# Where the weight tiles of a third branch are split into halves, and which engine makes one merged half

**Trace summary.** The page is one execution under the profiler, slowest core; times in us unless marked ns, Lnnn a source line. Parts: engine busy times, 40 slices in busy tenths (PEclk is TensorE's granted clock), DMA queues, the critical chain, the costliest instruction groups (busy, mean ns, idle before and its releaser), DMA issues.

```text
span 2668.9 us, 39364 instructions
## 1 busy us (share of the span) xinstructions
PE 2510.2 (94%) x16497; PEld 1443.4 (54%) x16734; DVE 1459.6 (55%) x2250; ACT 1038.0 (39%) x1665; POOL 720.9 (27%) x968
## 2 busy tenths in 40 slices
PE   5989998999999998899989999989999998999999
PEld 3566655555555585467554444735644444844444
DVE  4469855554322226788664432479966774533341
ACT  3457743323321114677443321333352233533230
POOL 0210000537777753300040000015354552011100
PEclk8999999999999999999999999999999999999999
DMA  6520023455532221300135532232212323233340
GB/s 242 175 76 18 2 80 131 158 179 189 191 132 87 88 72 51 114 17 2 48 111 190 181 119 95 77 103 77 74 56 95 103 95 102 65 94 95 99 154 32
DMA packets 205616, 271.43 MB, mean 102 GB/s; under 512 B 10047, under 2 KB 181438, under 8 KB 196222
## 3 DMA queue, kind: packets, MB, share of 16 engines
q1 hardware_dynamic: 199054, 247.05, 28.5%
q0 software_dynamic: 5280, 18.64, 1.9%
q10 hardware_dynamic: 1104, 3.21, 0.3%
HBM read 252.62 MB, written 10.49 MB: 99 GB/s over the span
## 4 chain that ended last, share of the span: by engine, by line
PE 70%; DVE 13%; ACT 7%; DMA 4%; issue 3%; POOL 1%; SPq 1%; DVEq 0%; ACTq 0%; POOLq 0%
PE PS L321 20%; PE PS L320 20%; PE PS L322 20%; DMA WS<-in_mlp_w 3%; DVE WB L299 2%; DVE SM L1076 2%; PE PS L552 2%; ACT WB L289 2%; PE PS L983 2%; DVE AR L1082 1%; ACT AR L1037 1%; ACT AR L1026 1%; DMA WS<-in_w_ada 1%; DVE X L1358 1%; DVE GT L1367 1%
## 5 line engine op out<-in xcount | busy, mean ns | idle before, releaser
L321 PE MATMUL PS<-H,WB 128*128 128x512 bf16 (+1 forms) x1954 | 676.3, 346 | 15.4 <-issue 5.0
L320 PE MATMUL PS<-H,WB 128*128 128x512 bf16 (+2 forms) x1911 | 660.9, 346 | 20.5 <-DVE WB L299 9.2
L322 PE MATMUL PS<-H,WB 128*128 128x512 bf16 (+2 forms) x1949 | 674.2, 346 | 1.3 <-issue 0.2
L299 DVE TENSOR_TENSOR WB<-WS,WB 128x2048 bf16<-128x2048 f32 (+2 forms) x154 | 348.5, 2264 | 497.8 <-ACT WB L289 497.6
L289 ACT ACTIVATE WB<-WS 128x2048 bf16<-128x2048 f32 (+2 forms) x154 | 275.3, 1788 | 533.5 <-PE PS L322 306.3
L320 PE MATMUL PS<-AR,WB 128*128 128x256 bf16 (+1 forms) x1124 | 365.1, 325 | 10.0 <-DVE AR L3165 3.6
L321 PE MATMUL PS<-AR,WB 128*128 128x512 bf16 (+1 forms) x1128 | 366.4, 325 | 1.3 <-issue 0.6
L322 PE MATMUL PS<-AR,WB 128*128 128x256 bf16 (+1 forms) x1123 | 364.0, 324 | 0.6
L320 PEld LDWEIGHTS PS<-H,WB 128*128 128x128 bf16 x1976 | 194.4, 98 | 252.9 <-issue 56.4
L322 PEld LDWEIGHTS PS<-H,WB 128*128 128x128 bf16 x1976 | 194.8, 99 | 167.0 <-issue 3.8
L321 PEld LDWEIGHTS PS<-H,WB 128*128 128x128 bf16 x1976 | 194.8, 99 | 159.9 <-issue 6.0
(11 more groups left out here) (461 smaller groups left out, 4134.5 us busy)
## 6 DMA issues: line engine op xcount, KB each, us to landing
WS<-in_mlp_w SPq DMA_DIRECT2D x64, 1024.0 KB, 5.3
WS<-in_w_ada SPq DMA_DIRECT2D x40, 1024.0 KB, 5.0
WS<-in_w_in SPq DMA_DIRECT2D x26, 1024.0 KB, 5.1
WS<-in_ada_w SPq DMA_DIRECT2D x24, 1024.0 KB, 4.9
WS<-in_ffn_w_in SPq DMA_DIRECT2D x44, 512.0 KB, 5.0
WS<-in_ffn_w_out SPq DMA_DIRECT2D x10, 1024.0 KB, 4.9
AR<-in_w_ada SPq DMA_DIRECT2D x8, 1024.0 KB, 13.2
e_scratch<-EB POOLq DMA_DIRECT2D x16, 512.0 KB, 4.2
```

The costliest lines, as they stand in the source:

```text
L299: e.tensor_tensor(lo, staged_as(i, lo), hi, SUB).then_inc(dv.sem, dv.mark(("lo", i)))
L320: e.matmul(out_, l[0], r[0], start=start, stop=False)
L321: e.matmul(out_, l[0], r[1], start=False, stop=False)
L322: return e.matmul(out_, l[1], r[0], start=False, stop=stop)
```

**Old kernel.**

- median of 3 runs: 2672.05 us
- the profiled execution: its time, its span: 2670.73 us, 2668.9 us
- TensorE (PE) busy: 2510.2 us, 94%
- VectorE (DVE) busy: 1459.6 us, 55%
- ScalarE (ACT) busy: 1038.0 us, 39%
- GpSimd (POOL) busy: 720.9 us, 27%
- TensorE on the chain that ended last: 70% of the span
- mean granted TensorE clock: 0.986

**Task.**

```
y_s5 = jax.nn.gelu(s5_ssm(su, ...))                       # 512 x 512
y_s5 = y_s5 * jax.nn.sigmoid(y_s5 @ s5_glu_w + s5_glu_b)  # the gated unit

gates = jax.nn.sigmoid(zg + branch_gate_b).reshape(bsz, t, N_BRANCH, D_MODEL)
merged = (gates[:, :, 0] * (y_gla @ proj_gla)
          + gates[:, :, 1] * (y_ml @ proj_ml)
          + gates[:, :, 2] * (y_s5 @ proj_s5))
return merged @ w_out
```

**Change tried.** On ScalarE and VectorE, the split of z23 moves from behind the gates' second sum of z22 to before the gated unit's first part; the split of p20 moves from the third to behind the second part; the split of output tile 1 moves from before the fourth part to behind it (it is then made by the next call, which names p21); the split of output tile 2 leaves this loop, and is made by the call that `wout_act` and `wout_dve` already have before the third output sum. The low half of merged part 6 is made by VectorE, not by GpSimd.

```diff
         def merged_by(m):
 
-            return dv if m in (3, 4, 7) else po
+            return dv if m in (3, 4, 6, 7) else po
...
                 if m == 0:
                     high_halves(e, through("wout", 0))
                 z_act(e, 2, 4 + m)
-                high_halves(e, (0, through("z23"), through("p20"), through("wout", 1))[m])
+                if m == 0:
+                    high_halves(e, through("z23"))
                 dv.wait_ge(e, ("glu", m))
                 e.activation(YS[m][:, 0, :], GLU[m], COPY).then_inc(ac.sem, ac.mark(("ys0", m)))
+                if m == 1:
+                    high_halves(e, through("p20"))
             for m in range(8):
-                high_halves(e, through(f"p2{m // 2 + 1}") if m < 6 else through("wout", 2))
+                if m < 6:
+                    high_halves(e, through(f"p2{m // 2 + 1}"))
                 if m > 1:
                     merged_act(e, m - 2)
...
             for m in range(4):
-                low_halves(e, through(*(("wout", 0), ("z23",), ("p20",), ("wout", 1))[m]))
+                if m == 0:
+                    low_halves(e, through("z23"))
                 ac.wait_ge(e, ("ys0", m))
                 e.tensor_tensor(YS[m][:, 1, :], GLU[m], YS[m][:, 0, :], SUB).then_inc(dv.sem, dv.mark(("ysb", m)))
+                if m == 1:
+                    low_halves(e, through("p20"))
             for m in range(8):
-                low_halves(e, through(f"p2{m // 2 + 1}") if m < 6 else through("wout", 2))
+                if m < 6:
+                    low_halves(e, through(f"p2{m // 2 + 1}"))
                 p_dve(e, 2, m)
                 if m in (5, 6):
                     merged_dve(e, m - 2)
             dv.wait_ge(e, ("weighed", 2, 7))
             e.tensor_tensor(BT[7], part[7], BT[7], ADD).then_inc(dv.sem, dv.mark(("part", 2, 7)))
+            merged_dve(e, 6)
             merged_dve(e, 7)
             wout_dve(e)
...
             merged_pool(e, 5)
-            merged_pool(e, 6)
```

**Predicted.** TensorE was taken to bound the stage, with everything behind moving up with it. Gains of 7.0 + 3.3 + 2.2 = 12.5 us gave 2659.6 us, range 2656.5 to 2665.5.

**Outcome.** New time over old: 0.9955, so close to no change.

The changed kernel took 2660.32 us (median of 4 runs, 2658.65 to 2660.89) against 2672.56 us for the kernel before (4 runs, 2670.46 to 2674.0): a ratio of 0.9955, 95% interval 0.9943 to 0.9967, that is 12.2 us less, with the interval at 9 to 15 us.

A forecast was written before the change was run, and what follows sets the result against it.

The forecast's parts named there:

- First term: Gates' tile split one sum earlier: the 4.9 us wait and 2.1 us of slow clock vanish, gain 7.0 us.
- The price with the clock in it: At the gates' tile: 4.9 us wait plus 2.1 us, its half tile taking 7.4 us at clock 0.69, 5.3 at 1.00.
- Second term: Gated unit's low half goes first: 3.6 us wait and about 1.5 us slow clock back, net 3.3 us.
- The new wait at the next projection tile: Output tile's split still precedes the next projection tile's, so TensorE waits there about 1.4 us.
- The 0.4 us at the tile behind it: Projection tile after the next one: perhaps 0.4 us more of waiting for TensorE.
- Third term: Before first output sum: VectorE makes a merged half, third output tile's split leaves; 2.2 of 3.2 us go.
- the third wait is GpSimd's last merged half: Before the first output sum: TensorE's 3.2 us wait, in two pieces, is for GpSimd's last merged half.
- lands just in time: Third output tile, split during the output sums, is ready just when TensorE needs it; no size given.

**Why the prediction was right.**

The prediction gave 2659.6 us, by 12.5 us in three terms; measured were 2660.3 us, and 12.82 us in the stage. The main cause: TensorE, which bounds the kernel here, stood 4.9, 3.6 and 3.2 us for halves that other engines made late, for the most part because of where the lists have the splits: z23's behind the sigmoid of the sum after which TensorE had nothing else to do, output tile 1's ahead of the gated unit's last half, and output tile 2's beside a sum of GpSimd's. After the change it stands 1.1 and 1.3 us, which is 9.3 us less (about 0.5 us of it taken back in two gaps too small for the list), and the two slow stretches that followed the first two waits, about 4 us, are gone, as the granted clock is 1.00 in the whole stage. TensorE's busy time hardly moved (2510.2 to 2511.2 us): nothing was computed faster.

First term, the wait for the gates' tile z23, whose split now stands one sum earlier: 7.0 us forecast (4.9 of wait and 2.1 of slow clock), 7.33 us measured. With that split late again, and all else changed, the stage was 6.67 us longer. With the same edit alone on the kernel before, the timed runs were 7.2 us shorter (4.3 to 10). The price with the clock in it was right: with 20 matmuls put into the wait of 4.9 us, the sum behind it ran at a clock of 1.00 and took 5.2 us, where the kernel before had 0.69 and 7.4 us. In the one traced execution of that kernel the gain to the third output copy was only 4.9 us, because the clock fell behind the later waits, and the second output sum took 4.44 us instead of 2.56.

Second term, the gated unit's last low half ahead of output tile 1's split: 3.3 us net forecast, 3.83 us measured. The new wait at the next projection tile was forecast at 1.4 us and was 1.1 us. The 0.4 us at the tile behind it did not come. ScalarE waited for that tile's load until 2232.68 us, but its low half was ready at 2235.00, before TensorE had ended the tile ahead of it (its product followed at 2235.83 us).

Third term, the end of the merge, where VectorE now makes the low half of part 6 and output tile 2's split has left the stage: 2.2 us forecast, 1.66 us measured. Here the prediction's step "the third wait is GpSimd's last merged half" was wrong for the larger part. Of the 3.2 us, 2.19 were a wait for the merged half of part 5, and only 1.06 us for the last one, part 6. Part 5's half was late because VectorE's split of output tile 2 (2251.51 to 2254.08 us) ran beside GpSimd's sum for part 5, which took 3.14 us; without a split beside it, in the changed kernel, it takes 1.53 us. With that split alone put back into the changed kernel the sum took 3.14 us again and the stage was 2.2 us longer to the first output copy and 4.1 us to the third; with part 6's half alone given back to GpSimd, 1.4 and 2.2 us. The figures of both kernels hold a fall of the clock to 0.50 that the trace of the kernel before did not have at this place. Without it, by estimates from the rows, they would be about 1.7 and 0.8 us to the first copy. They do not add up to the 1.66 us, so how this gain divides between the two edits stays open; the split is the larger. The prediction had counted the split's leaving in the same term, without this path.

That output tile 2's split, made during the output sums, lands just in time was right. VectorE's timeline of the kernel after has it here:

```profile
2256.05 2.29 DVE L299 TENSOR_TENSOR WB<-WS,WB 128x2048 bf16<-128x2048 f32 x1 [1.38 <-ACT WB L289]
```

It ends at 2258.34 us: the copy of the fourth output sum, after which TensorE needs the tile, starts at 2258.62 us, and no wait is listed.

That the total is met to 0.3 us has some luck in it: the three terms missed by 0.3, 0.5 and 0.5 us, the last to the other side. And the end of the merge was priced with no slow clock, as in the trace of the kernel before. In the three other executions traced with both of GpSimd's waits and without the whole change, the clock fell there to 0.50. From the first matmul of part 6 to the third output copy they took 8.07 to 8.76 us, and the kernel before 6.11 us, so the fall cost 2.0 to 2.7 us there (2.5 us with z23's split alone moved, 2.0 us with the gated unit's half alone moved). The prediction says nothing of such falls.

Whether the three parts are worth the same alone as together is not settled. In the traces, alone, the first brought 4.9 us and the second 0.9 us to the third output copy, and all together 12.8 us. In the timed runs, alone, they brought 7.2 us (4.3 to 10) and 3.2 us (0.8 to 5.9), and with the 1.7 us of the third that makes 12.1 us, as the whole change did (12.2 us). The traces are one execution each. Without the fall at the end, with those 2.5 and 2.0 us given back, the two parts alone would show about 7.4 and 2.9 us (an estimate), which is the timed account. Nothing here shows that the parts hinder or help each other by more than falls of the clock that differ between executions.

**What to carry to other kernels.**

Where TensorE bounds a kernel and waits for a helper, look at what stands ahead of the late piece in the lists of the engines on its way, and at what runs beside it on other engines. Here a split on VectorE stretched a sum on GpSimd from 1.53 to 3.14 us, and with it delayed the half that TensorE waited for; the wait named GpSimd only, and GpSimd's timeline showed a long instruction and no gap. Price a wait together with the slow clock behind it, but do not read the clock's share, or what one part of a change is worth, from one trace alone: the same program had its falls at other places in other executions. Filling a wait with work that nobody needs took away the slow stretch behind it and left the wait; removing the wait brought both.

**What the runs showed of the hardware.**

The fall of TensorE's clock is not tied to one length of wait. Behind waits of 2.19 and 1.06 us at the end of the merge the kernel before kept 1.00. Behind one of 2.18 us at the same place, in the changed kernel with output tile 2's split back, the granted clock was 0.50, and with part 6 on GpSimd it was 0.50 behind waits of 1.32 and 1.06 us. Nor does the fall always meet the first matmul: behind the wait of 4.9 us that matmul took 0.61 us, and behind one of 3.56 us, in the kernel with z23's split alone earlier, 0.39 us, with the clock at 0.56 over the next 3.3 us. Nor does an earlier fall decide it: the kernel before had one behind its wait of 3.6 us (0.65 over the next 4.8 us) and kept 1.00 at the end, while the kernel with z23's split alone earlier had one at that place and a second at the end.

A fall can also come in one execution of the same program and not in another. Up to the third branch all eight kernels are one program. It has a wait of 2.16 us near 1368 us. In the trace of the kernel before the clock is 0.50 behind it (window 1368.1 to 1373.1 us) and the matmuls take 0.40 to 0.42 us; in the trace of the kernel with the filled wait it is 1.00 (1369.1 to 1374.1 us) and they take 0.27 to 0.28 us:

```profile
1368.15 0.40 PE L320 MATMUL PS<-H,WB 128*128 128x256 bf16 x1 [2.16 <-DVE H L1375]
```

```profile
1369.17 0.28 PE L320 MATMUL PS<-H,WB 128*128 128x256 bf16 x1 [2.17 <-DVE H L1375]
```

Behind this wait the clock fell in three of the eight traces and not in the other five, where it had fallen some 15 us earlier instead. What decides is left open by these runs. The Trainium skill (TensorE: Matmul & The Clock Gate, "What's actually happening") says that the slow clock is the default and that activity releases it. The filled wait agrees: with 20 matmuls in it the next sum ran at 1.00 (5.2 us), without them at 0.69 (7.4 us).

VectorE's splits and GpSimd's sums and halves held each other up. The kernel after shows it in VectorE's and in GpSimd's timeline:

```profile
2236.98 2.17 DVE L299 TENSOR_TENSOR WB<-WS,WB 128x1024 bf16<-128x1024 f32 x1 [0.46 <-ACT WB L289]
```

```profile
2236.90 1.17 POOL L3214 TENSOR_TENSOR AR<-AR 128x512 bf16<-128x512 f32 x1
2238.21 2.07 POOL L3209 TENSOR_TENSOR AR<-AR 128x512 f32<-128x512 f32 x1
```

The split of a projection tile takes 1.23 us alone. Here it began 0.08 us after GpSimd's half and took 2.17 us, ending 1.08 us after that half's end (2238.07 to 2239.15 us). GpSimd's next sum, 1.27 us alone, began at 2238.21 and took 2.07 us, ending 1.13 us after the split's end. The Trainium skill (SBUF — State Buffer, "SBUF: two separate sides") calls the pair of ports that the two engines share an exclusive lock that is held for the whole instruction. By that rule each of the two would begin its work when the other ends, and the trace agrees: 1.08 and 1.13 us remain of 1.23 and 1.27 us. At the end of the merge it is the same: GpSimd's sum for part 5 ended 1.13 us after VectorE's split of output tile 2 in the kernel before, and 1.14 us after it in the changed kernel with that split put back. The split too was longer there, 2.57 and 3.24 us against 2.29 us in the output sums, where GpSimd is idle. VectorE's products, which read one of their two operands from PSUM, were not longer beside GpSimd: 0.68 us at 2239.07 us, in the middle of the sum of 2.07 us, and 0.69 us with GpSimd idle.
